# Expert 0's gather: indices from the token table, rows turned and split in halves of the feature dimension

### Which function is being tuned?

```python
def expert_choice_moe(x, w_router, w_gate, w_up, w_down):
    ...
    cap = CAPACITY_FACTOR * n_tok // N_EXPERTS
    xt = x.reshape(n_tok, D)
    aff = jax.nn.softmax(jnp.matmul(xt, w_router).astype(jnp.float32), axis=-1)
    gate, idx = lax.top_k(aff.T, cap)
    xg = xt[idx]
    h = jax.nn.silu(jnp.einsum('ecd,edf->ecf', xg, w_gate)) * jnp.einsum('ecd,edf->ecf', xg, w_up)
    y = jnp.einsum('ecf,efd->ecd', h, w_down) * gate[..., None].astype(x.dtype)
    out = jnp.zeros_like(xt).at[idx.reshape(-1)].add(y.reshape(-1, D))
    return out.reshape(B, S, D)
```

### Which lines change?

For expert 0 the indirect DMAs take their indices from `tokens` itself, and the copies to `index` and `gate` follow them. Its pieces are turned and evicted in the order 0, 2, 1; the rounding and the rest run once for each half of the features, and the first product waits for the second half ahead of k step 4. For the other experts the order is as it was, with counts of `x_split` and `x_rounded` doubled.

```diff
+    PIECES, FIRST_PIECES = (0, 1, 2), (0, 2, 1)
...
-                def fetch(x):
-
-
-                    for g in range(2):
-                        ge(pool, scattered[g], 16 * (x.e - 1))
+                def list_expert(x):
                     for g, first in enumerate((0, SAMPLE_ROW)):
                         pool.tensor_copy(index[:, x.i, g:g + 1], tokens[:, bass.ds(x.e + first, 1)]
                                          ).then_inc(expert_listed, 1)
                         pool.tensor_copy(gate[:, x.i, g:g + 1], gates[:, bass.ds(x.e + first, 1)]
                                          ).then_inc(expert_listed, 1)
+
+                def fetch_first():
+                    pool.wait_ge(tokens_ready, 1)
+                    for g, (rows, n, first) in enumerate(((rows_p, CAP_P, 0), (rows_s, CAP_S, SAMPLE_ROW))):
+                        pool.indirect_dma_start(rows[:, :].bitcast(F32), None, d["xn"],
+                                                bass.IndirectOffsetOnAxis(tokens[0:n, first:first + 1], 0)
+                                                ).then_inc(gathered[g], 16)
+                    list_expert(Expert(0, 0))
+
+                def fetch(x):
+
+
+                    for g in range(2):
+                        ge(pool, scattered[g], 16 * (x.e - 1))
+                    list_expert(x)
                     ge(pool, rows_transposed, 3 * x.e)
...
-                pool.wait_ge(tokens_ready, 1)
-                fetch(Expert(0, 0))
+                fetch_first()
...
-                def keep_rows(e):
-
-                    for c in range(3):
-                        dve.wait_ge(rows_transposed, 3 * e + c + 1)
-                        if c == 0:
-                            ge(dve, x_split, e)
+                def keep_rows(e, order):
+
+                    for n, c in enumerate(order):
+                        dve.wait_ge(rows_transposed, 3 * e + n + 1)
+                        if n == 0:
+                            ge(dve, x_split, 2 * e)
...
                 def rows_rest(e):
-                    dve.wait_ge(x_rounded, e + 1)
+                    dve.wait_ge(x_rounded, 2 * e + 2)
                     dve.tensor_tensor(x_parts[:, :, 1, :], xT[:, :, :], x_parts[:, :, 0, :].bitcast(F32),
+                                      ALU.subtract).then_inc(x_split, 2)
+
+                def first_rows_rest(half):
+                    ks = slice(HALF_KT * half, HALF_KT * (half + 1))
+                    dve.wait_ge(x_rounded, half + 1)
+                    dve.tensor_tensor(x_parts[:, ks, 1, :], xT[:, ks, :], x_parts[:, ks, 0, :].bitcast(F32),
                                       ALU.subtract).then_inc(x_split, 1)
...
-                keep_rows(0)
-                rows_rest(0)
+                keep_rows(0, FIRST_PIECES)
+                for half in range(2):
+                    first_rows_rest(half)
...
-                act.wait_ge(xT_kept, 3)
-                act.activation(x_parts[:, :, 0, :], xT[:, :, :], ACT.Copy).then_inc(x_rounded, 1)
+                for half in range(2):
+                    ks = slice(HALF_KT * half, HALF_KT * (half + 1))
+                    act.wait_ge(xT_kept, half + 2)
+                    act.activation(x_parts[:, ks, 0, :], xT[:, ks, :], ACT.Copy).then_inc(x_rounded, 1)
...
-                def transpose_rows(e):
+                def transpose_rows(e, order):
                     pe.wait_ge(gathered[0], 16 * (e + 1))
                     ge(pe, xT_kept, 3 * e)
-                    for c in range(3):
+                    for c in order:
...
-                transpose_rows(0)
-
-                def product(out, u, cols):
+                transpose_rows(0, FIRST_PIECES)
+
+                def product(out, u, cols, second_half=0):
 
                     w = parts[:, u % PARTS]
                     for k in range(KT):
+                        if k == HALF_KT and second_half:
+                            pe.wait_ge(x_split, second_half)
...
-                    pe.wait_ge(x_split, x.e + 1)
+                    pe.wait_ge(x_split, 1 if x.is_first else 2 * x.e + 2)
...
-                        product(gate_bank(f), u, cols)
+                        product(gate_bank(f), u, cols, second_half=2 if x.is_first and f == 0 else 0)
```

More of the change, by code:

```diff
@@ L1783, in step @@
                         if z == 9 and not x.is_last:
-                            keep_rows(x.e + 1)
+                            keep_rows(x.e + 1, PIECES)
                         if z == 11 and not x.is_last:
@@ L1885, in step @@
                             act.wait_ge(xT_kept, 3 * (x.e + 2))
-                            act.activation(x_parts[:, :, 0, :], xT[:, :, :], ACT.Copy).then_inc(x_rounded, 1)
+                            act.activation(x_parts[:, :, 0, :], xT[:, :, :], ACT.Copy).then_inc(x_rounded, 2)
                         if z == 14:
@@ L1989, in step @@
                     if not x.is_last:
-                        transpose_rows(x.e + 1)
+                        transpose_rows(x.e + 1, PIECES)
                     for g in range(2):
```

### What does the profiler show before the change?

How to read it: one execution, slowest core, us unless ns; L and a number is a source line. 1 busy time by engine, 2 the same in 40 slices (tenths; PEclk the granted TensorE clock), 3 DMA queues, 4 the chain that set the end, 5 groups by cost and what they waited for, 6 DMA issues and landing times.

```text
span 1822.7 us, 30848 instructions
## 1 busy us (share of the span) xinstructions
PE 1716.9 (94%) x10662; PEld 1570.5 (86%) x10662; DVE 1187.8 (65%) x2312; ACT 1031.7 (57%) x2030; POOL 411.9 (23%) x563
## 2 busy tenths in 40 slices
PE   6999999799999989996499999999999999999994
PEld 6789798689999978885499999999999999999993
DVE  4442433277777864237587777787777877778776
ACT  4433333278888982121266666676666766666665
POOL 1222302244455542220101111001110111100113
PEclk9999999899999999997699999999999999999997
DMA  7556635554544734233667778677777777776784
GB/s 230 126 161 185 184 111 150 150 164 145 145 139 135 206 114 139 104 115 136 223 219 256 264 240 271 244 252 259 246 259 245 253 265 248 235 257 241 262 290 189
DMA packets 203609, 367.08 MB, mean 201 GB/s; under 512 B 39183, under 2 KB 64783, under 8 KB 202959
## 3 DMA queue, kind: packets, MB, share of 16 engines
q1 hardware_dynamic: 190268, 320.92, 52.1%
q0 software_dynamic: 13248, 44.96, 9.5%
HBM read 321.67 MB, written 50.45 MB: 204 GB/s over the span
## 4 chain that ended last, share of the span: by engine, by line
PE 47%; DVE 3%; ACT 1%; POOL 1%; issue 0%; DMA 0%; DVEq 0%; ACTq 0%; POOLq 0%
PE psum L1946 21%; PE psum L1948 10%; PE psum L1965 3%; PE psum L1967 3%; PE psum L1969 3%; PE psum L1966 3%; PE psum L1968 3%; DVE weight_parts L1640 1%; PE psum L1934 1%; PE psum L1931 1%; DVE raw_weights L1696 1%; ACT weight_parts L1819 0%; DVE top_at L1308 0%; DVE affT L1310 0%; ACT xT_e L1851 0%
## 5 line engine op out<-in xcount | busy, mean ns | idle before, releaser
L1946 PE MATMUL psum<-x_parts,weight_parts 128*128 128x384 f32 x2048 | 586.3, 360 | 4.1 <-DVE x_parts L1683 4.1
L1948 PE MATMUL psum<-x_parts,weight_parts 128*128 128x192 f32 x2048 | 513.9, 251 | 0.0
L1640 DVE TENSOR_TENSOR weight_parts<-raw_weights,weight_parts 128x1024 fp32r<-128x1024 f32 x384 | 451.3, 1219 | 69.5 <-ACT weight_parts L1819 69.5
L1819 ACT ACTIVATE weight_parts<-raw_weights 128x1024 fp32r<-128x1024 f32 x384 | 382.8, 1055 | 28.1 <-PE psum L1969 16.4
L1948 PEld LDWEIGHTS psum<-x_parts,weight_parts 128*128 128x128 f32 x2048 | 392.7, 192 | 0.6
L1946 PEld LDWEIGHTS psum<-x_parts,weight_parts 128*128 128x128 f32 x2048 | 386.1, 189 | 5.0 <-DVE x_parts L1683 4.2
L552 PE MATMUL psum<-x_hi,w_parts 128*128 128x512 f32 x624 | 193.7, 390 | 1.6 <-DVE kS L419 1.6
L1576 POOL DMA_INDIRECT x<-y_p,index x15 | 24.1, 1608 | 640.5 <-DVE y_s L1691 640.5
L1846 ACT ACTIVATE h_parts<-up_sum 128x192 fp32r<-128x192 f32 x128 | 46.6, 364 | 173.6 <-DVE up_sum L1655 173.6
L1143 PE MATMUL psum<-w_o_parts,mixed_parts 128*128 128x512 f32 x576 | 139.1, 398 | 4.3 <-DVE w_o_parts L1234 4.3
L779 POOL TENSOR_TENSOR logits_da<-logits_da 128x512 f32<-128x512 f32 (+1 forms) x96 | 103.8, 1103 | 170.8 <-DVE logits_da L863 170.8
(11 more groups left out here) (204 smaller groups left out, 3109.3 us busy)
## 6 DMA issues: line engine op xcount, KB each, us to landing
raw_weights<-in_w_gate SPq DMA_DIRECT2D x32, 2048.0 KB, 7.8
raw_weights<-in_w_up SPq DMA_DIRECT2D x32, 2048.0 KB, 8.6
raw_weights<-in_w_down SPq DMA_DIRECT2D x32, 2048.0 KB, 8.4
mixed<-in_w_in SPq DMA_DIRECT2D x96, 256.0 KB, 4.1
q_parts<-q SPq DMA_DIRECT2D x192, 128.0 KB, 2.8
bias_da<-da_rows SPq DMA_DIRECT2D x32, 512.0 KB, 4.0
q<-mixed POOLq DMA_DIRECT2D x96, 128.0 KB, 3.0
mixed<-in_x SPq DMA_DIRECT2D x12, 512.0 KB, 5.4
```

The lines of the kernel that those rows point to most:

```text
L1640: dve.tensor_tensor(part_half(u, 1, half), src, part_half(u, 0, half).bitcast(F32), ALU.subtract).then_inc(split, 1)
L1819: act.activation(part_half(u, 0, half), src, ACT.Copy).then_inc(rounded, 1)
L1946: pe.matmul(out.rearrange("p (h n) -> p h n", h=2), w[:, 0, k, cols], x_parts[:, k, :, :], start=(k == 0), stop=False)
L1948: mm = pe.matmul(out[:, 0:SLOTS], w[:, 1, k, cols], x_parts[:, k, 0, :], start=False, stop=(k == KT - 1))
```

### How fast was the old version?

| what | value |
|---|---|
| median of 3 runs | 1823.3 us (1823.22 to 1824.35) |
| profiled execution: its own time, and its span | 1824.56 us, 1822.7 us |
| PE busy, share of the span | 1716.9 us, 94% |
| PE from 960 to 1760 us: busy, granted clock | 800.00 us of 800.00, 1.00 |
| waits of PE from 880 us to the end | 11.5 us for the rows of expert 0, 4.1 us for its split rows, 0.3 us once for `h_parts` |
| chain that ended last: shares of PE, DVE, ACT, POOL | 47%, 3%, 1%, 1% |

### Did it help?

The kernel needs nearly the same time, 0.34% less.

The changed kernel took 1816.8 us (median of 7 runs, 1815.77 to 1818.48) against 1823.47 us (1821.93 to 1824.35, 7 runs) before: a ratio of 0.9966, 95% interval 0.9957 to 0.9976, so 4.4 to 7.8 us less. The profiled execution has a span of 1816.0 us against 1822.7.

What follows compares the result with a forecast made beforehand. TensorE only waits for expert 0's rows, so what that chain loses comes off the whole: 4.0 us from the copies plus 1.6 from the halves, 5.6 us in sum, gives 1817.7 us, range 1815.8 to 1820.0.

Steps and rivals of the forecast that it cites:

- the gap ahead of the gather: On GpSimd before expert 0's gather: the 0.90 us gap stays, so the prompt gather begins near 879.7, 4.6 us sooner.
- The copies' term: Front of expert 0's gather on GpSimd: taking the four copies out gains 3.6 to 4.7 us, 4.0 likeliest.
- both gathers may pay 0.5 us: GpSimd's descriptor work for expert 0's prompt and sample rows, now against VectorE's splits: each may lose 0.5 us.
- The halves' term: Before the first product: halved rounding, 1.49 to about 0.75 us, and rest, 1.77 to about 0.9, gain 1.6 us.
- TensorE did not stop between the halves: First product: second half ready some 0.9 us later, four k steps take about 2 us, so TensorE should not stop.
- the stretch at the low clock: TensorE's first products: still granted 0.50 for 5.8 us; if the stretch comes out longer, half its growth is given back.
- grew by 20 us: Stop between halves and new transpose order keep TensorE's clock low some 20 us longer, costing 10 us: 1827.7 us; slower 0.02.
- ended at the same time of day as before: TensorE's low clock at the first products: if the clock rose at the same time as before, 3 us lost.
- the splits hold GpSimd until their end: Milder miss at expert 0's gather: VectorE's splits hold GpSimd until 883.3, leaving about 2.5 us of gain, 1820.8 us.

### Why was the prediction right?

The forecast was 1817.7 us, and 1816.8 us were measured. Its mechanism held: TensorE waits for the rows of expert 0, and what the chain of waits ahead of its first expert product loses comes off the whole. One step, the gap ahead of the gather, failed, and one cost was mis-sized; that they nearly cancelled is luck.

**The main cause.** Expert 0's gather no longer stands behind four small copies on GpSimd that VectorE's splits held up. In the kernel before they took 1.11, 1.13, 1.14 and 1.15 us, each about as long as one split of VectorE (four in 4.62 us). With the gather part of the change alone (indices from the table, the copies behind the gathers) the first product came 4.21 us sooner after the cast that completes the table, and the kernel took 1819.32 us against 1823.96, 4.6 us less. With one wait added to the kernel before, so that the splits begin only when the copies are done, the copies took 0.55 us in all, and that alone gave 3.45 us of the chain and 3.2 us of time (ratio 0.9982, 0.9973 to 0.9992).

The Trainium skill says that a VectorE instruction with two SBUF inputs contends with a GpSimd instruction that reads SBUF (SBUF — State Buffer, "Who interferes with whom"). By that rule, copies from SBUF under two-input subtractions wait, and the trace agrees: 1.1 us under the splits, 0.12 to 0.18 us without them.

**That the chain's gain reaches the end.** The prediction read it from TensorE's waits in the kernel before: next to none after the first product. It held; after the change there are 0.3 us of them later on. From the end of the cast to the first product the chain fell from 16.76 to 11.08 us, and these 5.68 us lie within the 6.7 us (4.4 to 7.8) that the kernel took less.

**The copies' term, 4.0 us forecast, 4.2 measured.** This term is what comes off by taking the copies out of the front of the gather. Its sum held while two of its parts missed and nearly made up for each other. The step "GpSimd's gap of 0.90 us ahead of a gather stays" failed: the gap was 0.28 us. It was 0.90 us in the three kernels whose first gather follows the copies, with short copies too, and 0.28 us in the three whose first gather reads the table itself, so neither slow copies nor VectorE makes it. What does stays open: on the way through the copies `fetch` also waits for `expert_listed` and increments a further semaphore ahead of the gather, which `fetch_first` does not, and in the kernel before expert 1's gather began 0.83 us after the transposes that released it (891.48 to 892.31), with its copies done since 887.18. The step "both gathers may pay 0.5 us" was mis-sized: the descriptor work (GpSimd's record of a gather) took 1.80 and 1.82 us under the splits. With the splits moved ahead of the cast in the changed kernel it took 1.09 and 0.95 us, and the chain paid 0.71 us of the difference for the first gather and about 0.1 us for the second. At the start of the sample rows' gather this makes 4.60 us for the copies (878.79 to 883.39), plus 0.62 for the shorter gap, less 0.71 for the first gather: 4.51 us (6.91 us after the cast before, 2.40 after). At least 0.16 us of it went to a slower landing of the sample rows, 4.73 us against 4.57 at most.

**The halves' term, 1.6 us forecast.** This term is what comes off by rounding and subtracting only half of the features ahead of the first product. From the turned sample rows to the product the time fell from 4.05 to 2.61 us, 1.44 us. The halves are a little dearer than half: 0.85 us for the rounding and 0.97 us for the rest, where 0.75 and 0.9 were taken. With the order and the halves alone, and the copies in front as before, the chain was 1.31 us shorter and the kernel took 1821.87 us, 2.1 us less. The order adds nothing that can be seen: the sample rows were turned 7.29 us after the cast with the gather part alone, in the old order, and 7.26 us in the changed kernel; the halves were not run in the old order. TensorE did not stop between the halves, as foretold.

**The ways to lose that did not come.** The forecast took the stretch at the low clock as unchanged. It was about 5.8 us before and 5.4 us after, worth 0.2 us; it neither grew by 20 us nor ended at the same time of day as before. Nor did the splits hold GpSimd until their end: they ended at 882.64 us, and both gathers had begun by then, at 878.40 and 880.51.

**The rest of the difference.** 0.68 us of the 6.7 between the profiled executions lie ahead of the cast. Nothing there is changed, and executions differ by more: in three further kernels whose stages up to the experts are the same the cast ended between 876.83 and 878.32 us.

### What carries over to other kernels?

A tiny instruction on an engine that feeds the critical path can cost as much as a large one of another engine that holds it up, here 1.1 us instead of 0.12 to 0.18: look for 128x1 copies whose time equals the neighbour's instruction, and either leave them out of the path or order the neighbour behind them. Splitting a stage in halves pays for what stands last in the chain, here 1.4 us; a new order of arrival paid nothing here, where the last to arrive was a transfer. Here TensorE had next to no later waits, and the chain ahead of its first product could be forecast from rows to within a microsecond, with the help of two misses that nearly cancelled.

### What did the runs show of the hardware that was not expected?

GpSimd's record of a gather can grow by much more than the landing of its rows is delayed: the sample gather's record was 1.82 us in the changed kernel and 0.95 us with the splits moved away, and the rows landed 4.73 and 4.64 us after its start.

The Trainium skill tells of a probe in which a `tensor_tensor` did not stall DMA, and infers that this is because it takes only the read interface while descriptor generation needs the write interface (SBUF — State Buffer, "Who interferes with whom"). Here the descriptor work of gathers that read their indices from SBUF went from 1.09 and 0.95 us to 1.80 and 1.82 us under such subtractions; the measurement decides. Whether it was the reading of the indices or the writing of the descriptors that was held up, no run separates.

After the idle stretch TensorE ran its first products at a granted clock of 0.50 (1.2 GHz) for different lengths from kernel to kernel, with products back to back in all. Two windows, of the kernel with the gather part alone and of the one with the order and the halves alone (stretch, length, busy of each engine, granted clock, DMA share, GB/s), are those in which it rose to 1.00 (2.4 GHz):

```profile
897.00:898.00 1.00, 1.00 (x8) 1.00 (x8) 0.00 (x0) 0.00 (x0) 0.00 (x0) 0.86 1.05 408
```

```profile
895.00:896.00 1.00, 1.00 (x5) 1.00 (x4) 0.42 (x1) 0.00 (x0) 0.00 (x0) 0.52 0.68 160
```

A mean of 0.86 puts the rise at 897.28 and one of 0.52 at 895.96: 6.4 us after the first product (890.87) in the one and 3.6 us (892.34) in the other. Half of that difference, 1.4 us, is time, as much as the halves bring. Each is one execution, so whether the kernel or the moment decides it stays open; it is a reason not to read single times here closer than a microsecond or two.
